# An attention job holds one head and two query tiles instead of two heads and one query tile

**Trace summary.** One profiled execution on the slowest core, in us unless ns is written; L12 is line 12 of the kernel. 1 busy time (PEld: TensorE's weight loads), 2 busy tenths in 40 slices (PEclk: granted clock), 3 DMA queues, 4 the chain that ended last, 5 costly groups with the idle time before them and its releaser, 6 DMA issues.

```text
span 1555.9 us, 25183 instructions
## 1 busy us (share of the span) xinstructions
PE 1438.8 (92%) x10568; PEld 1300.6 (84%) x10568; DVE 860.0 (55%) x1272; ACT 755.1 (49%) x1229; POOL 174.3 (11%) x96
## 2 busy tenths in 40 slices
PE   6999879998999998998799989999999999899888
PEld 2888768998899998997798888999998787688777
DVE  3446757656666565567656665544474543227641
ACT  3455446654645434564365545544544455335551
POOL 0001110011000000001100110000002432134321
PEclk8899999999999999998899999999999999999899
DMA  8954345565788795532445656965451212022420
GB/s 311 351 173 151 92 143 198 199 229 161 244 297 308 263 328 176 198 119 89 135 163 190 217 190 207 331 217 190 163 170 56 82 55 82 28 95 76 136 82 28
DMA packets 196147, 269.29 MB, mean 173 GB/s; under 512 B 7101, under 2 KB 175810, under 8 KB 189762
## 3 DMA queue, kind: packets, MB, share of 16 engines
q1 hardware_dynamic: 196034, 267.68, 50.3%
HBM read 266.61 MB, written 1.05 MB: 172 GB/s over the span
## 4 chain that ended last, share of the span: by engine, by line
PE 75%; DVE 12%; ACT 6%; issue 3%; POOL 2%; SPq 1%; DMA 1%; DVEq 0%; ACTq 0%; POOLq 0%
PE first_dense L1604 12%; PE first_dense L1606 11%; PE first_dense L1608 11%; PE first_dense L986 5%; PE first_dense L988 5%; PE first_dense L989 5%; DVE first_w_lo L542 3%; PE first_dense L1767 2%; PE first_s L1604 2%; PE first_s L1608 2%; PE first_s L1606 2%; PE first_misc L225 2%; ACT first_w_hi L536 1%; PE first_o L1604 1%; PE first_t L1604 1%
## 5 line engine op out<-in xcount | busy, mean ns | idle before, releaser
L542 DVE TENSOR_TENSOR first_w_lo<-first_raw,first_w_hi 128x1024 fp32r<-128x1024 f32 (+2 forms) x308 | 370.5, 1210 | 306.9 <-ACT first_w_hi L536 305.2
L536 ACT ACTIVATE first_w_hi<-first_raw 128x1024 fp32r<-128x1024 f32 (+2 forms) x308 | 314.8, 1029 | 271.8 <-PE first_dense L1608 118.9
L1604 PE MATMUL first_dense<-first_h_parts,first_w_hi 128*128 128x256 f32 x1312 | 376.8, 287 | 13.1 <-DVE first_sq L2157 7.0
L1606 PE MATMUL first_dense<-first_h_parts,first_w_hi 128*128 128x256 f32 x1312 | 372.5, 284 | 0.0
L1608 PE MATMUL first_dense<-first_h_parts,first_w_lo 128*128 128x256 f32 x1312 | 372.3, 284 | 0.0
L1604 PEld LDWEIGHTS first_dense<-first_h_parts,first_w_hi 128*128 128x128 f32 x1312 | 252.4, 192 | 25.9 <-issue 12.6
L1606 PEld LDWEIGHTS first_dense<-first_h_parts,first_w_hi 128*128 128x128 f32 x1312 | 252.7, 193 | 0.1
L1608 PEld LDWEIGHTS first_dense<-first_h_parts,first_w_lo 128*128 128x128 f32 x1312 | 252.5, 192 | 0.0
L699 POOL TENSOR_TENSOR first_w_lo<-first_raw,first_w_hi 128x1024 fp32r<-128x1024 f32 x41 | 99.2, 2424 | 475.7 <-ACT first_w_hi L692 475.7
L988 PE MATMUL first_dense<-first_parts,first_w_hi 128*128 128x512 f32 (+1 forms) x384 | 132.4, 345 | 0.0
L986 PE MATMUL first_dense<-first_h_parts,first_w_hi 128*128 128x512 f32 (+1 forms) x320 | 114.5, 358 | 8.4 <-issue 4.9
(11 more groups left out here) (381 smaller groups left out, 2872.4 us busy)
## 6 DMA issues: line engine op xcount, KB each, us to landing
first_raw<-in_w_in SPq DMA_DIRECT2D x78, 1024.0 KB, 5.0
first_raw<-in_w_ff SPq DMA_DIRECT2D x64, 1024.0 KB, 5.6
first_units<-in_w_ada SPq DMA_DIRECT2D x41, 1024.0 KB, 4.9
first_raw<-in_w_out SPq DMA_DIRECT2D x16, 1024.0 KB, 5.0
first_mb<-in_w_mod SPq DMA_DIRECT2D x14, 1024.0 KB, 7.0
first_units<-in_w_mod SPq DMA_DIRECT2D x10, 1024.0 KB, 6.0
first_raw<-in_w_uq SPq DMA_DIRECT2D x8, 576.0 KB, 3.8
first_raw<-in_w_o_sb SPq DMA_DIRECT2D x4, 1024.0 KB, 6.6
```

Source lines behind the costliest of these rows:

```text
L536: act.activation(w_hi[g % SPLIT][:, c], raw[g % CHUNK_RING][:, c], ACT.Copy).then_inc(hi_made, 1)
L542: dve.tensor_tensor(w_lo[g % SPLIT][:, c], raw[g % CHUNK_RING][:, c], w_hi[g % SPLIT][:, c].bitcast(F32), ALU.subtract).then_inc(lo_made, 1)
L1604: pe.matmul(out, still[0](t), moving[0](t), start=start and t == n == 0, stop=False, skip_group_check=True)
L1606: pe.matmul(out, still[0](t), moving[1](t), start=False, stop=False, skip_group_check=True)
```

**Old kernel.**

| | before |
|---|---|
| time, median of three runs | 1553.37 us (1549.67 to 1557.73) |
| the profiled execution's own time | 1557.73 us |
| its span | 1555.9 us |
| TensorE matmul busy | 1438.8 us (92% of the span) |
| VectorE busy | 860.0 us (55%) |
| ScalarE busy | 755.1 us (49%) |
| TensorE's share of the chain that ended last | 75% |

**Computes.**

```python
def _latent_attention(q, k, v, kc, vc):
    k_all = jnp.concatenate([kc, k], axis=1)          # 512 keys
    v_all = jnp.concatenate([vc, v], axis=1)
    def one_block(qi):                                # 128 queries
        sc = jnp.einsum('bqkgd,bskd->bkgqs', qi, k_all, preferred_element_type=jnp.float32)
        p = jax.nn.softmax(sc, axis=-1).astype(v_all.dtype)
        return jnp.einsum('bkgqs,bskd->bqkgd', p, v_all)
...
    o_att = jax.nn.silu(parts[3]) * _latent_attention(q, k, v, kc, vc)
    out = jnp.concatenate([o_f, o_att, o_c, o_p], axis=-1) @ w_out
    x_new = x + gate[:, None] * out
    if ctx_out:                                       # first layer only
        oc_att = jax.nn.silu(parts_c[3]) * _context_attention(qc, kc, vc)   # 256 keys
```

**Modification.** The list of jobs runs over the sequence and the head, instead of over the sequence, the pair of heads and the query tile. The loop inside a job runs over the two query tiles, where it ran over the two heads. The score products of a job read the 64 partitions of one head for both tiles, each after a wait of its own for the tile's probability buffer. The value products of a job fill 64 partitions and 256 columns, tile by tile, each tile behind its own wait; before, they filled 128 partitions and 128 columns, the heads in turn, behind one wait. The gate, the high part and the low part are applied to 64x256 instead of 128x128. The numbers of jobs and of products stay.

```diff
-            jobs = [(s, p, i) for s in range(SEQ2) for p in range(2) for i in range(2)]
+            jobs = [(s, h) for s in range(SEQ2) for h in range(4)]
...
                 if name == "att":
-                    s, p, i = jobs[e]
-                    c = slice(s * S + i * P, s * S + (i + 1) * P)
-                    return silu["za"][:, p, c], lambda part: results(2 + p, part)[:, c]
+                    s, h = jobs[e]
+                    r = slice(HD * (h % 2), HD * (h % 2) + HD)
+                    c = slice(s * S, (s + 1) * S)
+                    return silu["za"][r, h // 2, c], lambda part: results(2 + h // 2, part)[r, c]
...
                 def scores(n):
-                    s, p, i = jobs[n]
+                    s, h = jobs[n]
...
-                    if n:
-                        reach(pe, prob2_ready, 2 * n)
-                    for e in range(2):
-                        r = slice(HD * e, HD * e + HD)
-                        keys = (qk[r, 2, :] if p == e else k_other[r, :])[:, s * S:2 * S]
-                        pe.matmul(s_bank[e][:, 0:2 * S - s * S], qk[r, p, s * S + i * P:s * S + (i + 1) * P], keys,
+                    r = slice(HD * (h % 2), HD * (h % 2) + HD)
+                    keys = (qk[r, 2, :] if h // 2 == h % 2 else k_other[r, :])[:, s * S:2 * S]
+                    for i in range(2):
+                        if n:
+                            reach(pe, prob2_ready, 2 * n - 1 + i)
+                        pe.matmul(s_bank[i][:, 0:2 * S - s * S], qk[r, h // 2, s * S + i * P:s * S + (i + 1) * P], keys,
                                   start=True, stop=True).then_inc(scores2_done.sem, 1)
...
                 def values(n):
-                    s, p, _ = jobs[n]
+                    s, h = jobs[n]
                     if n:
                         reach(pe, o_read, n)
                     nk = 4 - 2 * s
-                    reach(pe, prob2_t_ready, 2 * n + 2)
-                    for t in range(nk):
-                        for e in range(2):
-                            last = pe.matmul(o_bank[HD * e:HD * e + HD, 0:P], v2[:, 2 * s + t, HD * p:HD * p + HD],
-                                             prob2_t[e][:, t * P:(t + 1) * P], start=t == 0, stop=t == nk - 1)
+                    for i in range(2):
+                        reach(pe, prob2_t_ready, 2 * n + i + 1)
+                        for t in range(nk):
+                            last = pe.matmul(o_bank[HD * (h % 2):HD * (h % 2) + HD, i * P:(i + 1) * P],
+                                             v2[:, 2 * s + t, HD * (h // 2):HD * (h // 2) + HD],
+                                             prob2_t[i][:, t * P:(t + 1) * P], start=t == 0, stop=t == nk - 1)
                     last.then_inc(values2_done.sem, 1)
...
                 def after_values(n):
+                    s, h = jobs[n]
                     part, _ = result_part(("att", n))
                     reach(dve, values2_done, n + 1)
-                    dve.tensor_tensor(part, part, o_bank[:, 0:P], ALU.mult).then_inc(result_ready.sem, 1)
+                    dve.tensor_tensor(part, part, o_bank[HD * (h % 2):HD * (h % 2) + HD, 0:S], ALU.mult).then_inc(
+                        result_ready.sem, 1)
```

More of the change, by code:

```diff
@@ L1049, in scores @@
                         wait_evacuated2(pe, unit_no["v", 0])
-                    if n:
-                        reach(pe, prob2_ready, 2 * n)
-                    for e in range(2):
-                        r = slice(HD * e, HD * e + HD)
-                        keys = (qk[r, 2, :] if p == e else k_other[r, :])[:, s * S:2 * S]
-                        pe.matmul(s_bank[e][:, 0:2 * S - s * S], qk[r, p, s * S + i * P:s * S + (i + 1) * P], keys,
+                    r = slice(HD * (h % 2), HD * (h % 2) + HD)
[4 more added lines that the diff above has]
+                        pe.matmul(s_bank[i][:, 0:2 * S - s * S], qk[r, h // 2, s * S + i * P:s * S + (i + 1) * P], keys,
                                   start=True, stop=True).then_inc(scores2_done.sem, 1)
                 def by_keys(n):
-                    s = jobs[n][0]
+                    s, h = jobs[n]
                     for i in range(2):
```

**Forecast.** TensorE was taken as the bound: 14 us of lost overlap (nearer 17 with the remainder), about 1 us of element-wise work, less 1 to 2 us for earlier starts; forecast 1568 us, slower by 0.9%, range 1561 to 1574.

**Effect.** The edit cost 0.91% of the run time.

The changed kernel takes 1569.19 us beside 1551.91 us of the kernel before, medians of four runs each, 17.3 us apart. Over all timed runs, eight of the changed kernel among them, the ratio is 1.0091 with a 95% interval of 1.0061 to 1.0120: about 14 us slower, between 9.5 and 18.6.

The account below looks back on a forecast made before the run.

Parts of the forecast that it names:

- TensorE bounds the stretch, so that what it gains or loses moves the end: From 1222 to 1345 us TensorE is busy 118.08 of 123 us, so its attention-job time moves the end almost one for one.
- The overlap of the old jobs is read from start times, and partitions decide it: In attention jobs, score products on different partition halves start together at 1254.32 us; on shared partitions, scores and values go serially.
- The size: 1.4 us for a job with 512 keys, 14 in sum, or 17 if the part of 1.06 us that isn't passes remains: TensorE's added time: 0.68 + 0.72 us in eight 512-key jobs, about half in four 256-key jobs; 14 us, or nearer 17.
- Given back: 1 to 2 us in the second layer, against about 1 us of wider element-wise work: Second layer: first halves of values and scores wait for one tile, returning 1 to 2 us; wider operations cost about 1.
- The wider element-wise work: Work on a result at 64x256: about 0.1 us more by operation, three by job; about 1 us on the second layer's chain.
- A wait of its own for each tile lets the first half start earlier: First half of values and scores waits for one tile instead of two; may give back 1 to 2 us, second layer.

**Why the prediction was right in outcome, and which of its terms were mis-sized.**

The main cause: two products of an attention job that used different halves of the partitions ran side by side on TensorE, and the change put both on the same half, so they run one after the other. The change takes 1.0091 times the time before (1.0061 to 1.0120, some 14 us). With the score products alone back on different partitions the kernel took 1.0026 times, with the value products alone 1.0042 times, and with both 1.0001 times (0.9984 to 1.0018). The slowdown and its cause were forecast; that 15 us stood so near the measured 14 is luck in part, as two terms erred in opposite directions.

- **TensorE bounds the stretch, so that what it gains or loses moves the end.** Right in the first layer: TensorE stood idle for 0.7 of 95.2 us there before, and the stretch grew by 9.4 us where its records grew by 10.3. In the second layer it stood idle for 9.25 of 57.8 us, and only 3.9 of 6.9 us came through.
- **The overlap of the old jobs is read from start times, and partitions decide it.** Right for the scores; for the values the order counts too. The two score products of a job started within 0.01 us of each other, and four records took 1.06 us; on shared partitions they took 1.91. The Trainium skill says this in "TensorE: Matmul & The Clock Gate", section "Why this matters for your kernels": products whose operands lie in different partitions land in different row groups of the array and run concurrently, and outputs in different partitions do the same by column groups. This trace agrees with both: 1.91/1.06 = 1.80 for rows, 1.89/1.02 = 1.85 for columns. But sixteen value records of the kernel before, eight of one head ahead of eight of the other instead of the heads in turn, took 1.51 us though they still filled different partitions: long blocks overlap only in part.
- **The size: 1.4 us for a job with 512 keys, 14 in sum, or 17 if the part of 1.06 us that isn't passes remains.** This is the term that was mis-sized. The prediction took 0.22 us for a float32 product over 256 columns; it is one of the two passes (records) of such a product, but its sums count records, so this slip does not change them. A pass of 512 columns was put at 0.435 us, so two in a row account for 0.87 of the 1.06 us of a job; the remaining 0.19 us was there after the change too (1.91 = 4 x 0.435 + 0.17), and so with the values (1.89 = 16 x 0.109 + 0.15). Subtracting the whole old duration from bare passes took that remainder off once too often, twice by job. Measured are 1.72 and 0.86 us, 17.2 in sum, so the second figure was the right one and should have been the first. (The remainder of the scores alone, which the prediction names, makes about 16; it takes that of the values as well to reach 17.)
- **Given back: 1 to 2 us in the second layer, against about 1 us of wider element-wise work.** The give-back was too small, and most of it came another way than by the earlier starts that were forecast: 17.2 us of records became 13.3 us of stretch, 3.9 us less. In the second layer TensorE's waits for the transposes' input, behind VectorE's division, shrank by 1.9 us and its wait for the copies ahead of the value products by 0.5; in the first layer 0.7 us of idle time went. That longer products fill the wait for the division is borne out by the other runs: its longest case was 6.8 us with both overlaps put back, 5.7 with the scores' alone, 6.0 with the values' alone. The waits of the two kernels, before and after (us in total, times, longest):

```profile
...
PE first_t L1065 <- DVE first_sq L1438: 7.4, 2, 6.2
...
```

```profile
...
PE first_t L1065 <- DVE first_sq L1439: 5.5, 2, 4.8
...
```

Of the remaining 0.8 us, about 0.5 is the clock behind that wait, an estimate from the windows by engine, where the granted clock is the third number from the end (before, then after):

```profile
...
1476.40:1480.40 4.00, 4.00 (x21) 4.00 (x20) 0.17 (x1) 1.32 (x3) 2.38 (x1) 0.50 0.01 2
1480.40:1484.00 3.60, 3.60 (x32) 3.47 (x31) 1.23 (x1) 1.06 (x1) 0.00 (x0) 0.99 0.84 293
...
```

```profile
...
1483.00:1486.30 3.30, 3.30 (x19) 3.30 (x18) 0.17 (x1) 1.32 (x3) 2.38 (x1) 0.56 0.00 0
1486.30:1490.00 3.70, 3.70 (x32) 3.58 (x30) 1.23 (x1) 1.06 (x1) 0.00 (x0) 1.00 0.77 267
...
```

The clock fell to 0.50, the 1.2 GHz level, while TensorE waited. Once at work again it stayed there for 6.1 us before (1474.5 to 1480.6) and for 5.0 after (1481.1 to 1486.0), and on the chain a record of the dense units took 0.21 us at that level and 0.12 at the other. Over the second layer's stretch the mean of the granted clock was 0.91 in the kernel before and the one with both overlaps put back, where the wait was 6.2 and 6.8 us, and 0.94 in the four others, where it was 4.8 to 6.0. The prediction had no term for the clock, and no run set it apart from the wait.

- **The wider element-wise work.** The sizes were right (0.11 to 0.13 us more for each operation, 0.1 forecast). What the chain got of it lies within the 1.5 us by which the kernel with both overlaps put back exceeds the kernel before in the two stretches. In the second layer, where about 1 us was forecast, that is 0.9 us; no run parts it from the new job order.
- **A wait of its own for each tile lets the first half start earlier.** Seen once, in the second layer: before, two copies of 0.97 us together stood ahead of the value products on the chain, and after only one of 0.49 us, so the products started 0.48 us sooner behind the copies' start and then took 0.84 us longer. It is the 0.5 us of the wait for copies above; ahead of the scores TensorE had no recorded wait in these stretches in either kernel, so nothing was to be gained there.

The chain before and after at that job:

```profile
...
1495.59 0.97 ACT first_area L1222 x2
...
1496.70 1.11 PE first_o L1076 x16
...
```

```profile
...
1503.36 0.49 ACT first_area L1223
...
1503.98 1.95 PE first_o L1076 x16
...
```

The errors in the two terms, 3 us too little lost and some 3 us too little given back, went against each other. Nor do the terms add up to the forecast: 14 us lost, 1 for the element-wise work and 1 to 2 given back make 13 to 14, or 16 to 17 with the remainder; the 15 us stands between the two without a reason given. 1568 us was forecast and 1569.19 measured, but over a kernel before that was put at 1553 and in the result had a median of 1551.91; the ratio says 14 us, the forecast 15.

**What to carry to other kernels.**

Before regrouping work into jobs, look at which products stand close together on TensorE's queue and whether they use different partitions of their operands or of their outputs: records that start together are overlap that the regrouping can lose, here 1.8 times the time of those products. When you price lost overlap, compare like with like: either bare passes with bare passes, or whole groups with whole groups, since the time at a group's start stays. And where the bounding engine has idle time next to the work that grows, take that idle time off the loss.

**What was not expected of the hardware.**

Products on different partitions don't have to stand in turn on the queue. Four records of one head followed by four of the other took 0.59 us, the same as in turn; eight and eight took 1.51 us beside 1.02 in turn and 1.89 on the same partitions. In the pool's means, which go in blocks of four as well, sixteen records of 256 columns took 1.94 us, 0.12 us each, beside 0.22 us for such a record that runs alone. The blocks of eight saved 1.89 - 1.51 = 0.38 us, the time of three to four records of 0.109 us, and the blocks of four hid all four of one head. How far ahead the engine starts a record was not measured beyond these block lengths.
